# Attention scores of a head pair: 64-row products of both heads in turn in place of 128-row products by head

### What is the reference?

```python
q = _rmsnorm(proj[..., :hw].reshape(bsz, seq, FOX_HEADS, HEAD_DIM), g_q)
k = _rmsnorm(proj[..., hw:2 * hw].reshape(bsz, seq, FOX_HEADS, HEAD_DIM), g_k)
...
s = jnp.einsum('bqhd,bkhd->bhqk', q[:, t0:t1], k[:, :t1]).astype(jnp.float32) * scale
s = s + c[:, :, t0:t1, None] - c[:, :, None, :t1]
mask = np.arange(t1)[None, :] <= np.arange(t0, t1)[:, None]
s = jnp.where(mask, s, -jnp.inf)
p = jax.nn.softmax(s, axis=-1).astype(v.dtype)
outs.append(jnp.einsum('bhqk,bkhd->bqhd', p, v[:, :t1]))
```

### Which lines change?

The high and the low keys (and queries) of both heads now lie in one tile each, head 0 in partitions 0 to 63 and head 1 in 64 to 127; each is made by one instruction of 128 partitions where it took two (keys) or four (queries). `scores` makes three 64-row matmuls (high·high, high·low, low·high) for each block of keys and head, the two heads' in turn, always 192 columns; it then adds the diagonals by one 384-column matmul for a bank, and the masks by one 384-column matmul for each of the two banks that need them. `max_scores` multiplies the high parts alone in 64-row matmuls. The work goes by bank (`BLOCK_ORDER`) and no longer by head: the maxima, the diagonals and the exponentials follow that order, and the exponentials start only when all products of the pair and the bank's diagonals are through.

```diff
             def k_low(i):
-                for e in range(2):
-                    ...
-                    G.tensor_tensor(k_hl[other, i % 2, e, :], c_n[own, 0:T], k_hl[own, i % 2, e, :].bitcast(F32),
-                                    ALU.subtract).then_inc(k_lo_ready, 1)
+                pool.wait_ge(k_hi_ready, i + 1)
+                G.tensor_tensor(k_hl[:, i % 2, 1, :], c_n[:, 0:T], k_hl[:, i % 2, 0, :].bitcast(F32),
+                                ALU.subtract).then_inc(k_lo_ready, 1)
...
             def max_diag(i, n):
-                e = HEAD_ORDER[n]
+                b = BLOCK_ORDER[n]
                 act.wait_ge(max_found, 2 * i + n + 1)
...
+                c = slice(OWN, W) if b else slice(0, OWN)
+                for e in HEAD_ORDER:
+                    ins = A(diag[:, i % 2, e, c], ident[:, 0:c.stop - c.start], ACT.Copy, scale=neg_max[:, i % 2, e, b:b + 1])
+                ins.then_inc(diag_ready, 1)
...
             def qk_high(i):
...
+                A(k_hl[:, i % 2, 0, :], c_n[:, 0:T], ACT.Copy).then_inc(k_hi_ready, 1)
                 if i:
                     max_diag(i - 1, 0)
...
+                A(q_hl[:, i % 2, 0, :], c_n[:, T:T + W], ACT.Copy).then_inc(q_hi_ready, 1)
...
-                for kb in range(TB):
+                for kb, e in ((kb, e) for kb in (2 * b, 2 * b + 1) for e in HEAD_ORDER):
...
             def q_low(i):
...
+                V.tensor_tensor(q_hl[:, i % 2, 1, :], c_n[:, T:T + W], q_hl[:, i % 2, 0, :].bitcast(F32),
+                                ALU.subtract).then_inc(q_lo_ready, 1)
...
+            def max_scores(i, blocks=BLOCK_ORDER):
+
+                pe.wait_ge(k_hi_ready, i + 1)
+                pe.wait_ge(q_hi_ready, i + 1)
...
+                for b in blocks:
...
+                    for e in HEAD_ORDER:
+                        own = slice(HD * e, HD * e + HD)
+                        mm(bank(4 + 2 * e + b, 0, keys_n), q_hl[own, i % 2, 0, OWN * b:OWN * b + P], k_hl[own, i % 2, 0, 0:keys_n],
+                           start=True, stop=False)
+                    for e in HEAD_ORDER:
+                        pick = ident_r[:, 2 * i + e:2 * i + e + 1].to_broadcast([P, P])
+                        mm(bank(4 + 2 * e + b, 0, keys_n), pick, negc_r[:, 0:keys_n], start=False, stop=False)
+                        ins = mm(bank(4 + 2 * e + b, keys_n - P, P), ident_r[:], mask_n[b], start=False, stop=True)
+                    ins.then_inc(max_scored, 1)
 
             def scores(i):
 
-                pe.wait_ge(q_lo_ready, 4 * i + 4)
-                for n, e in enumerate(HEAD_ORDER):
-                    pe.wait_ge(diag_ready, 2 * i + n + 1)
-                    for kb in range(TB):
-                        first = 0 if kb < TB - 1 else OWN
-                        dst = bank(4 + 2 * e + kb // 2, W * (kb % 2), W - first)
-                        k_b = k_hl[:, i % 2, e, P * kb:P * kb + P]
-                        mm(dst, k_b, q_hh[:, i % 2, e, first:W], start=True, stop=False)
-                        mm(dst, k_b, q_ll[:, i % 2, e, first:W], start=False, stop=False)
-                        ins = mm(dst, ones_r[:], diag[:, i % 2, e, first:W], start=False, stop=kb < 2)
-                        if kb >= 2:
-                            m = mask_t[kb - 2]
-                            ins = mm(bank(4 + 2 * e + 1, W * (kb % 2), OWN if kb == 2 else P), ident_r[:], m,
-                                     start=False, stop=True)
+                pe.wait_ge(k_lo_ready, i + 1)
+                pe.wait_ge(q_lo_ready, i + 1)
+                for n, b in enumerate(BLOCK_ORDER):
+                    pe.wait_ge(max_found, 2 * i + n + 1)
+                    for kb in (2 * b, 2 * b + 1):
+                        for k_part, q_part in ((0, 0), (0, 1), (1, 0)):
+                            for e in HEAD_ORDER:
+                                own = slice(HD * e, HD * e + HD)
+                                mm(bank(4 + 2 * e + b, W * (kb % 2), W), k_hl[own, i % 2, k_part, P * kb:P * kb + P],
+                                   q_hl[own, i % 2, q_part, :], start=kb % 2 == 0 and k_part + q_part == 0, stop=False)
+                pe.wait_ge(diag_ready, 2 * i + 2)
+                for b in BLOCK_ORDER:
+                    for e in HEAD_ORDER:
+                        dst = bank(4 + 2 * e + b, 0, 2 * W)
+                        ins = mm(dst, ones_r[:], diag[:, i % 2, e, None, :].to_broadcast([P, 2, W]), start=False, stop=b == 0)
+                        if b:
+                            ins = mm(dst, ident_r[:], mask_t, start=False, stop=True)
                     ins.then_inc(scored, 1)
```

More of the change, by code:

```diff
@@ L125 @@
 C_OND, C_IDENT, C_BLK, C_ANTI, C_PAIR, C_KEPT = 0, 128, 256, 384, 512, 640
-C_MASKN, C_MASKT, C_HOT, C_NEG, C_ALL = 640, 896, 1088, 1344, 1600
+C_MASKN, C_MASKT, C_HOT, C_NEG, C_ALL = 640, 896, 1280, 1536, 1792
 HOTS = 256
@@ L148, in shape_constants @@
     c[:, C_MASKT:C_MASKT + OWN] = np.where(256 + r[:, None] > W0 + np.arange(OWN)[None, :], MASK_NEG, 0.0)
-    c[:, C_MASKT + OWN:C_MASKT + OWN + P] = np.where(r[:, None] > r[None, :], MASK_NEG, 0.0)
+    c[:, C_MASKT + W + OWN:C_MASKT + 2 * W] = np.where(r[:, None] > r[None, :], MASK_NEG, 0.0)
     u = np.arange(HOTS)
@@ L255, in build @@
         att = area + 48 * KB
-        k_hl, q_hh, q_ll, c_raw, c_sq, c_y, c_n, diag = stack(
-            att, ("k_hl", [P, 2, 2, T], F32R), ("q_hh", [P, 2, 2, W], F32R), ("q_ll", [P, 2, 2, W], F32R),
+        k_hl, q_hl, q_gap, c_raw, c_sq, c_y, c_n, diag = stack(
+            att, ("k_hl", [P, 2, 2, T], F32R), ("q_hl", [P, 2, 2, W], F32R), ("q_gap", [P, 2, 2, W], F32R),
             ("c_raw", [P, T + W], F32), ("c_sq", [P, T + W], F32), ("c_y", [P, T + W], F32),
@@ L302, in build @@
         mask_n = [masks_r[:, 0:P], masks_r[:, P:2 * P]]
-        mask_t = [masks_r[:, 2 * P:2 * P + OWN], masks_r[:, 2 * P + OWN:3 * P + OWN]]
+        mask_t = masks_r[:, 2 * P:2 * P + 2 * W]
         hot, neg = (ctemp[:, c - C_KEPT:c - C_KEPT + HOTS] for c in (C_HOT, C_NEG))
@@ L313, in build @@
         HEAD_ORDER = (1, 0)
-        MAX_BLOCKS = ((1, 0), (1, 1), (0, 1), (0, 0))
+        BLOCK_ORDER = (1, 0)
         V_BANK = (4, 6, 4, 0)
@@ L477, in k_low @@
                 pool.wait_ge(lo_pool, AHEAD + max(i - 1, 0))
-                for e in range(2):
[L479 to L482, removed]
-                    G.tensor_tensor(k_hl[other, i % 2, e, :], c_n[own, 0:T], k_hl[own, i % 2, e, :].bitcast(F32),
-                                    ALU.subtract).then_inc(k_lo_ready, 1)
+                pool.wait_ge(k_hi_ready, i + 1)
+                G.tensor_tensor(k_hl[:, i % 2, 1, :], c_n[:, 0:T], k_hl[:, i % 2, 0, :].bitcast(F32),
+                                ALU.subtract).then_inc(k_lo_ready, 1)
             k_low(0)
-            pool.wait_ge(k_lo_ready, 2)
+            pool.wait_ge(k_lo_ready, 1)
             for i in range(PAIRS):
@@ L490, in _ @@
                     k_low(i + 1)
-                    pool.wait_ge(k_lo_ready, 2 * i + 4)
+                    pool.wait_ge(k_lo_ready, i + 2)
                 low(i + AHEAD)
@@ L606, in max_diag @@
             def max_diag(i, n):
-                e = HEAD_ORDER[n]
+                b = BLOCK_ORDER[n]
                 act.wait_ge(max_found, 2 * i + n + 1)
-                A(diag[:, i % 2, e, 0:OWN], ident[:, 0:OWN], ACT.Copy, scale=neg_max[:, i % 2, e, 0:1])
-                A(diag[:, i % 2, e, OWN:W], ident, ACT.Copy, scale=neg_max[:, i % 2, e, 1:2]).then_inc(diag_ready, 1)
+                c = slice(OWN, W) if b else slice(0, OWN)
+                for e in HEAD_ORDER:
+                    ins = A(diag[:, i % 2, e, c], ident[:, 0:c.stop - c.start], ACT.Copy, scale=neg_max[:, i % 2, e, b:b + 1])
+                ins.then_inc(diag_ready, 1)
             def qk_high(i):
@@ L615, in qk_high @@
                     act.wait_ge(scored, 2 * (i - 1))
-                for e in range(2):
-                    own, other = slice(HD * e, HD * e + HD), slice(HD - HD * e, P - HD * e)
-                    A(k_hl[own, i % 2, e, :], c_n[own, 0:T], ACT.Copy).then_inc(k_hi_ready, 1)
+                A(k_hl[:, i % 2, 0, :], c_n[:, 0:T], ACT.Copy).then_inc(k_hi_ready, 1)
                 if i:
                     max_diag(i - 1, 0)
[L621 to L624, removed]
+                A(q_hl[:, i % 2, 0, :], c_n[:, T:T + W], ACT.Copy).then_inc(q_hi_ready, 1)
             def exps(i, n):
-                e = HEAD_ORDER[n]
+                b = BLOCK_ORDER[n]
                 act.wait_ge(scored, 2 * i + n + 1)
@@ L637, in exps @@
                     act.wait_ge(bias_row_stored, 16)
-                for kb in range(TB):
+                for kb, e in ((kb, e) for kb in (2 * b, 2 * b + 1) for e in HEAD_ORDER):
                     first = 0 if kb < TB - 1 else OWN
-                    src = bank(4 + 2 * e + kb // 2, W * (kb % 2), W - first)
+                    src = bank(4 + 2 * e + kb // 2, W * (kb % 2) + first, W - first)
```

(60 more changed lines are left out.)

### What does the profiler show before the change?

One profiled execution on the slowest core, in us unless ns is written; L12 is line 12 of the kernel. 1 busy time (PEld: TensorE's weight loads), 2 busy tenths in 40 slices (PEclk: granted clock), 3 DMA queues, 4 the chain that ended last, 5 costly groups with the idle time before them and its releaser, 6 DMA issues.

```text
span 461.7 us, 7263 instructions; the slowest of 8 cores (457.2 to 461.7 us)
## 1 busy us (share of the span) xinstructions
PE 445.6 (97%) x2910; PEld 372.4 (81%) x2910; DVE 301.1 (65%) x427; ACT 236.2 (51%) x403; POOL 171.5 (37%) x97
## 2 busy tenths in 40 slices
PE   6699999999999999999899999999999999999996
PEld 5689898888889889998899999999999775433331
DVE  2778856799999968879799998665464345211100
ACT  3845555867687675359578777544442135110000
POOL 0212332133033213121399999877775300000000
PEclk9799999999999999999999999999999999999999
DMA  7995432205220220239987667667996999999994
GB/s 135 328 314 204 170 105 91 92 7 153 92 93 1 92 92 1 92 133 306 334 319 258 217 256 251 225 254 234 292 351 223 294 333 336 336 346 344 344 329 177
DMA packets 17105, 98.78 MB, mean 214 GB/s; under 512 B 2064, under 2 KB 4512, under 8 KB 5808
## 3 DMA queue, kind: packets, MB, share of 16 engines
q1 hardware_dynamic: 17040, 98.31, 63.8%
q10 hardware_dynamic: 32, 0.02, 0.0%
HBM read 98.04 MB, written 0.28 MB: 213 GB/s over the span
## 4 chain that ended last, share of the span: by engine, by line
PE 68%; DVE 12%; DMA 9%; ACT 8%; issue 2%; SPq 0%; POOL 0%; DVEq 0%
PE ps L1340 23%; PE ps L1341 10%; DMA raw<-tiles 9%; PE ps L1525 8%; ACT p_t L641 3%; PE ps L1245 3%; PE ps L1246 2%; PE ps L1247 2%; PE ps L1597 2%; DVE den L959 1%; ACT k_hl L618 1%; PE ps L1229 1%; DVE q_ll L934 1%; PE ps L1230 1%; PE ps L1231 1%
## 5 line engine op out<-in xcount | busy, mean ns | idle before, releaser
L463 POOL TENSOR_TENSOR w_lo<-raw,w_hi 128x768 fp32r<-128x768 f32 (+2 forms) x47 | 119.2, 2538 | 75.6 <-ACT w_hi L539 75.0
L539 ACT ACTIVATE w_hi<-raw 128x2048 fp32r<-128x2048 f32 x47 | 89.5, 1910 | 35.7 <-PE ps L1341 31.0
L812 DVE TENSOR_TENSOR w_lo<-raw,w_hi 128x1280 fp32r<-128x1280 f32 (+2 forms) x47 | 87.6, 1865 | 25.5 <-ACT w_hi L539 25.4
L1340 PE MATMUL ps<-xg_hl,w_hi 128*128 128x384 f32 x256 | 73.6, 360 | 2.5 <-DVE w_lo L812 1.8
L1340 PE MATMUL ps<-r_hl,w_hi 128*128 128x384 f32 x256 | 72.9, 359 | 0.0
L1341 PE MATMUL ps<-xg_hl,w_lo 128*128 128x192 f32 x256 | 64.1, 250 | 0.0
L1341 PE MATMUL ps<-r_hl,w_lo 128*128 128x192 f32 x256 | 64.1, 250 | 0.0
L483 POOL TENSOR_TENSOR k_hl<-c_n,k_hl 64x512 fp32r<-64x512 f32 x16 | 20.6, 1289 | 86.9 <-ACT k_hl L618 85.3
L1340 PEld LDWEIGHTS ps<-xg_hl,w_hi 128*128 128x128 f32 x256 | 48.1, 188 | 3.5 <-DVE w_lo L812 2.3
L1341 PEld LDWEIGHTS ps<-r_hl,w_lo 128*128 128x128 f32 x256 | 48.9, 191 | 0.0
L1341 PEld LDWEIGHTS ps<-xg_hl,w_lo 128*128 128x128 f32 x256 | 48.9, 191 | 0.0
(11 more groups left out here) (248 smaller groups left out, 952.4 us busy)
## 6 DMA issues: line engine op xcount, KB each, us to landing
raw<-tiles SPq DMA_DIRECT2D x88, 1024.0 KB, 10.9
x_in<-x SPq DMA_DIRECT2D x2, 512.0 KB, 9.6
x_in<-x SPq DMA_DIRECT2D x1, 768.0 KB, 13.1
h<-x SPq DMA_DIRECT2D x1, 768.0 KB, 15.7
hk<-ext SPq DMA_DIRECT2D x2, 384.0 KB, 8.2
raw<-tiles SPq DMA_DIRECT2D x2, 256.0 KB, 11.2
ctemp<-consts SPq DMA_DIRECT2D x1, 480.0 KB, 10.2
raw<-tiles SPq DMA_DIRECT2D x1, 384.0 KB, 11.1
```

Of the source, the lines that this page charges most:

```text
L463: G.tensor_tensor(w_lo[split_slot(t)][:, c], raw[raw_slot(t)][:, c], w_hi[split_slot(t)][:, c].bitcast(F32), ALU.subtract).then_inc(lo_poo ...
L539: A(w_hi[split_slot(t)][:], raw[raw_slot(t)][:], ACT.Copy).then_inc(w_hi_ready, 1)
L812: V.tensor_tensor(w_lo[split_slot(t)][:, c], raw[raw_slot(t)][:, c], w_hi[split_slot(t)][:, c].bitcast(F32), ALU.subtract).then_inc(lo_dve, 1)
L1340: mm(dst, st_hi, mv, start=start, stop=False)
```

### How long did it take before?

| what | value |
|---|---|
| two runs | 462.8 and 494.31 us (median 478.55) |
| profiled execution, slowest core's span | 463.45 us, 461.7 us |
| TensorE (PE) busy | 445.6 us, 97% |
| weight load (PEld) busy | 372.4 us, 81% |
| VectorE (DVE) busy | 301.1 us, 65% |
| ScalarE (ACT) busy | 236.2 us, 51% |
| GpSimd (POOL) busy | 171.5 us, 37% |

### What was predicted before the run?

TensorE's own time was taken to bound the pairs' loop. Shorter scores and rough scores, less shape changes and late exponentials, gave some 0.5 us a pair, 4 us for eight, from 462.8 us: 459 us, range 451 to 467.

### What happened to the run time?

Run time went up by 0.87%.

The changed kernel takes 467.47 us (median of 11 runs, 466.25 to 469.08), the kernel before beside it 463.25 us (median of 10 runs). The ratio is 1.0087, with a 95% interval of 1.0069 to 1.0106: slower by about 4 us, where 459 us was forecast. One of the ten runs before (494.31 us) and most executions on the experiments' chips had the cores of one die, or of both, at a lower granted clock, with every kernel; the ratio leaves that run out, and the experiments are compared by the four cores of the other, undisturbed die.

The account below looks back on a forecast made before the run.

Parts of the forecast that it names:

- TensorE's own time is what counts; the work that the other engines lose only opens slack: In the pairs' loop TensorE is busy 14.97 of 15 us, so lost copies and subtractions elsewhere by themselves end nothing sooner.
- The late exponentials may hold the value products up by 0.2 us a pair: Exponentials starting near the end of a pair's scores may delay its value products by 0.2 us.
- The two heads' 64-row matmuls overlap: In a pair's scores, 24 products of 64 rows replace 16 of 128 and, overlapping, cost about 1.4 us.
- The forecast for the scores: A pair's scores: 1.4 us of products plus 1.0 us for diagonals and masks, 2.4 against 3.3 us.
- The strongest way to the other side: 64-row matmuls in the scores don't overlap, 2.8 us; a pair takes 1.1 us more, kernel about 472 us; no own chance.
- The overlap saves at most 0.4 us in the rough scores: In the rough scores, overlapping 64-row matmuls save at most 0.4 us more a pair.
- each of six changes between 64 and 128 rows costs about 0.1 us: On TensorE, six changes a pair between 64 and 128 rows cost about 0.1 us each, 0.6 us.
- the sum: Savings in scores and rough scores, less row changes and the exponentials' delay: some 0.5 us a pair, 4 us for eight.

### Why was the prediction wrong?

The main cause of the loss is a new wait of TensorE. The change went from heads to banks, so the first exponentials of a pair start only 0.16 us before the end of its scores, where they had started 1.5 us before it. On ScalarE the squares of a later pair stand behind these exponentials; the low parts of the squares on VectorE, and the norm sums on TensorE, follow. TensorE waits 0.65 us there, six times (3.8 us), and in the pair measured it loses 0.24 us more before the matmuls run at their pace again. With the squares put ahead of the exponentials, and nothing else altered, the changed kernel came back from 475.38 to 470.45 us, just under the 471.59 us of the kernel before on the same chip. With the late start alone put into the kernel before, the same wait appeared there, 6.1 us in six times.

The chain view, which follows the work that ended last back to what released it, shows the same. In the kernel before, from 100 to 160 us, the chain holds no work of TensorE: it runs over ScalarE and VectorE, one round a pair, 15.78 us from exponentials to exponentials (in us: start, length, what):

```profile
114.80 1.18 ACT p_t L641 x4
...
121.68 1.36 DVE den L959
...
130.58 1.18 ACT p_t L641 x4
```

In the changed kernel it goes from the exponentials over the squares and their low parts to the norm sums, and on through TensorE to the scores and the next exponentials, 16.43 us a round:

```profile
116.10 0.93 ACT p_t L634 x3
117.03 0.69 ACT c_sq L588
117.75 0.80 ACT c_hi L596
118.57 0.90 DVE c_lo L906
119.52 0.50 PE ps L1267
...
129.76 1.51 PE ps L1304 x24
...
132.53 0.93 ACT p_t L634 x3
```

With the squares first the chain of these pairs lies on TensorE alone, and a pair takes 15.50 us.

Point by point:

- *TensorE's own time is what counts; the work that the other engines lose only opens slack.* Here the forecast of 459 us failed. ScalarE and VectorE did lose 13.6 and 14.4 us of work, but the time won was of no use where ScalarE's order did not let it work. In one pair ScalarE stood still for 2.26 us before the first exponentials; for the last 0.87 us of these the inputs of the squares were ready, and the squares queued behind. A view of the kernel before that was at hand, and was not weighed, is the chain above: TensorE was busy 14.97 of 15 us, and a round of the other two took as long as its pair.
- *The late exponentials may hold the value products up by 0.2 us a pair.* The late start was seen, its price and its way were not: it came through the squares between the two groups of exponentials, and the norm sums that need them. From the end of the scores to the value products it was 3.55 us before (116.22 to 119.77) and is 4.44 after (115.94 to 120.38): 0.89 us in place of 0.2, 0.65 of it the wait and 0.24 around it.
- *The two heads' 64-row matmuls overlap.* Right: 24 of them start within 1.52 us (129.69 to 131.21), 0.063 us each, where the 128-row ones took 0.116. The forecast for the scores was 2.4 us for 3.34, with two changes of tile shape at 0.1 us 2.6, and 2.68 was measured. The strongest way to the other side, that they don't overlap, did not come about; the kernel got slower on another way.
- *The overlap saves at most 0.4 us in the rough scores, and each of six changes between 64 and 128 rows costs about 0.1 us.* The changes cost about twice that. Before the two 64-row products of 512 columns TensorE takes 0.32 us from start to start (124.67 to 124.99) where 0.23 is the pace; the next 128-row matmul starts 0.43 us after them, and its successor 0.34 us later. That is 0.09, 0.20 and 0.11 us over the pace, 0.4 us for a change there and back; the forecast had taken the last of the three alone. Four of the six changes lie in the rough scores, where only two products stand between them. There the overlap gives back less than the changes take: the rough scores took 1.98 us a pair before and 2.35 after. With their products over 128 rows alone a pair took 16.05 us in place of 16.43. For TensorE's own work the sum had a gain of 0.7 us a pair (0.5 with the 0.2 for the late exponentials); without the wait it was 15.78 - 15.50 = 0.28, and with the rough scores on 128 rows as well 0.63.

So two terms were mis-sized: the late start, 0.89 us for 0.2, which decided the sign, and the changes of tile shape, 0.37 us of loss in the rough scores for none. Together they are the whole loss: with the squares ahead of the exponentials and the rough scores over 128 rows, the changed kernel took 486.15 us beside 489.27 of the kernel before on that chip.

The Trainium skill, in "TensorEngine Tiling (Array Packing)", section Key Properties, says that a change of the tiling mode drains TensorE and that different tiles can load weights and multiply in parallel. This trace agrees with both: behind two 64-row products of 512 columns the next 128-row matmul started 0.43 us later, where 0.23 us is the pace; and 24 64-row matmuls in a row, each with its own weights, ran at 0.063 us each.

What stays open: with the late start alone put into the kernel before, the loss was 10.9 us, more than the 5 to 8 expected. There the exponentials wait for the second head's scores too, and the chain shows these scores, 1.8 us on TensorE, inside the round of ScalarE and VectorE, which takes 17.5 us a pair in place of 15.78. How much of the 10.9 us the norm sums' wait would cost by itself was not told apart.

### What carries over to other kernels?

When an operation is regrouped so that its results come out together at the end, look at what stands behind their consumer in that consumer's own queue, and not only at who reads the results: here ScalarE stood idle with squares that could have run behind a wait, and TensorE waited 0.65 us a pair for them. Freed time on ScalarE or VectorE shortened nothing while the order there kept a link of the chain behind a later event; moving the ready work ahead of the wait was one line, and worth 4.9 us. Split a matmul by rows where many such matmuls follow one another: here a change of tile shape there and back took 0.4 us, so two products between changes lost time, while 24 in a row ran at 0.063 us each in place of 0.116.

### What did the hardware show that was not expected?

- 64-row matmuls of the two halves in turn, 192 columns each, start every 0.063 us with their weights loaded anew each time; 128-row ones of 192 columns start every 0.11 us. Each of these loads is recorded with 187 ns, as one of 128 rows is with 191: the records got no shorter, but more of them overlap.
- A lone pair of 64-row matmuls between 128-row ones won nothing, though the two run at the same time (one row of 0.50 us holds both): 0.43 us from the first of two 512-column products to the next matmul, and 0.46 us for 128 rows; the 64-row pair has 0.09 us before and 0.11 us behind it on top.
- The wait of TensorE cost more than its idle time: after the 0.65 us of waiting for `c_lo` the next matmul started 0.33 us later (119.52 to 119.85), where 512 columns otherwise pass in 0.23.
